# A decoder layer with experts: one row fetch per pass, eight row buffers, and gate and up weights as one piece

## The edit

- A row of `x2d` grows from 1026 to 2562 float32 words: residual (1024), normed row (512 words that hold 1024 bf16), gate row `gt2` (1024), two expert weights. The mixing stage writes the normed row there instead of to `h2d`, and one more DMA for each tile copies the sequence's gate row to its 128 rows.
- A pass fetches its rows with one indirect DMA instead of three, into one of eight buffers instead of five (residual) and four (normed row, gate row). The fetch for pass p+3 waits for the output rows of pass p-5; that of the residual before waited for those of pass p-2.
- Gate and up weights of a side are one tile of 8192 columns with one indirect DMA a pass; it is issued once the up product has been made.
- The store of pass p-3 is issued ahead of the row fetch for p+3.
- ScalarE squares the residual of pass p-2 ahead of the second silu of pass p.
- The zeroing of the row buffers is issued before the wait for the mixing stage's stores; the tables use another scratch tile, and the index of the gate row is no longer computed.

```diff
-    XW = 1026
+    XW = 2562
...
-        x2g = [rB.alloc(f"x2g{i}", [128, XW], F32) for i in range(5)]
-        Gg = [rB.alloc(f"Gg{i}", [128, D], F32) for i in range(4)]
+        row = [rB.alloc(f"row{i}", [128, XW], F32) for i in range(8)]
+        x2g = [r[:, 0:D] for r in row]
+        hg = [r[:, D:D + 512].bitcast(BF16) for r in row]
+        Gg = [r[:, 1536:1536 + D] for r in row]
+        wg2 = [r[:, 2560:2562] for r in row]
...
-                    e.dma_start(out=h2d[gt * 128:(gt + 1) * 128, :], in_=hb[hs][:]).then_inc(SEM[f"st_h2{hs}"], 16)
+                    e.dma_start(out=x2d[gt * 128:(gt + 1) * 128, D:D + 512].bitcast(BF16), in_=hb[hs][:]).then_inc(SEM[f"st_h2{hs}"], 16)
+                    e.dma_start(out=x2d[gt * 128:(gt + 1) * 128, 1536:1536 + D], in_=mod_scr[gt // NT:gt // NT + 1, 5 * D:6 * D].partition_broadcast(128)).then_inc(SEM["st_gate"], 16)
...
-            def load_h(p):
-                if p >= 4:
-                    e.wait_ge(SEM["m_xtr"], p - 3)
...
-            def load_x2(p):
-                if p >= 5:
-                    e.wait_ge(SEM["m_yo"], p - 4)
...
-            def load_g(p):
-                if p >= 4:
-                    e.wait_ge(SEM["m_y"], 2 * (p - 3))
...
+            def load_row(p):
+                if p >= 8:
+                    e.wait_ge(SEM["m_yo"], p - 7)
+                e.indirect_dma_start(out=row[p % 8][:], out_offset=None, in_=x2d, in_offset=bass.IndirectOffsetOnAxis(ap=gidx[:, p:p + 1], axis=0),
+                                     bounds_check=lim_tok, oob_is_err=False).then_inc(SEM[f"l_row{p % 8}"], 16)
...
             for p in range(NPASS + 3):
                 for x in range(2):
                     if p + 1 < NPASS:
-                        e.wait_ge(SEM["m_g"], 2 * p + x + 1)
-                        next_weight(0, x, p + 1)
                         e.wait_ge(SEM["m_u"], 2 * p + x + 1)
-                        next_weight(1, x, p + 1)
+                        next_weight(0, x, p + 1)
+                    if x == 0 and p >= 3:
+                        store(p - 3)
                     if x == 0 and p + 3 < NPASS:
-                        load_h(p + 3)
-                        load_x2(p + 3)
-                        load_g(p + 3)
-                if p >= 3:
-                    store(p - 3)
+                        load_row(p + 3)
                 if 1 <= p < NPASS:
                     e.wait_ge(SEM["m_dn"], 2 * p)
                     for x in range(2):
-                        next_weight(2, x, p)
+                        next_weight(1, x, p)
```

More of the change, by code:

```diff
@@ L108, in build_nc @@
     wsc_in = nc.dram_tensor("wsc_in", [len(WBLK), 128, 2048], BF16).ap()
-    wsc = [nc.dram_tensor(f"wsc_{w}", [NE * 128, 4096], BF16).ap() for w in "gud"]
+    wsc = [nc.dram_tensor("wsc_gu", [NE * 128, 8192], BF16).ap(), nc.dram_tensor("wsc_d", [NE * 128, 4096], BF16).ap()]
     od = nc.dram_tensor("od", [NTOK, D], BF16).ap()
     x2d = nc.dram_tensor("x2d", [NTOK, XW], F32).ap()
-    h2d = nc.dram_tensor("h2d", [NTOK, D], BF16).ap()
     tab = nc.dram_tensor("tab", [NP * RS + 128, 1], F32).ap()
@@ L191, in build_nc @@
         rB = Region(nc, OW0, SB_LIMIT, "B")
-        wg = [rB.alloc(f"wg{i}", [128, 4096], BF16) for i in range(2)]
-        wu = [rB.alloc(f"wu{i}", [128, 4096], BF16) for i in range(2)]
+        wgu = [rB.alloc(f"wgu{i}", [128, 8192], BF16) for i in range(2)]
         wd = [rB.alloc(f"wd{i}", [128, 4096], BF16) for i in range(2)]
-        hg = [rB.alloc(f"hg{i}", [128, D], BF16) for i in range(4)]
         xT = [rB.alloc(f"xT{i}", [128, 8, 128], BF16) for i in range(2)]
@@ L218, in build_nc @@
         mch = rB.alloc("mch", [128, (NP - 1) * NPASS], F32)[:]
-        bigt = Gg[0][:, 0:12 * NK]
+        bigt = mch[:, 0:12 * NK]
         idrow = tb[:, 0:128]
-        tokf = tb[:, 128:128 + NPASS]
-        tokg = tb[:, 256:256 + NPASS]
         ps = [st.enter_context(nc.psum_tensor(f"ps{i}", [128, 1024], F32)) for i in range(4)]
@@ L240, in build_nc @@
                "dve_mask", "dve_of", "dve_ss", "dve_osb", "dve_osw", "dve_res", "dve_d2", "dve_h2T", "dve_lgT", "dve_lg",
-               "dve_route", "dve_route1", "dve_route2", "dve_msum", "dve_idx", "dve_wab", "st_wab",
+               "dve_route", "dve_route1", "dve_route2", "dve_msum", "dve_idx", "dve_wab", "st_wab", "st_gate",
                "pool_ms", "pool_hb", "pool_rope", "pool_wob", "pool_h2", "mix_done")
@@ L1170, in mix_pool @@
                         ex, w = c // 3, c % 3
-                        e.dma_start(out=wsc[w][ex * 128:(ex + 1) * 128, :], in_=w_exp[ex, :, w * 4096:(w + 1) * 4096]).then_inc(SEM["l_wcast"], 16)
+                        dst = wsc[1][ex * 128:(ex + 1) * 128, :] if w == 2 else wsc[0][ex * 128:(ex + 1) * 128, w * 4096:(w + 1) * 4096]
+                        e.dma_start(out=dst, in_=w_exp[ex, :, w * 4096:(w + 1) * 4096]).then_inc(SEM["l_wcast"], 16)
                 elif k == "wob":
@@ L1301, in mix_sp @@
                     e.wait_ge(SEM["dve_wab"], 2 * (seq + 1))
-                    e.dma_start(out=x2d[seq * S:(seq + 1) * S, D:D + 2].rearrange("(t p) c -> p t c", p=128),
+                    e.dma_start(out=x2d[seq * S:(seq + 1) * S, 2560:2562].rearrange("(t p) c -> p t c", p=128),
                                 in_=wab[:, seq * NT:(seq + 1) * NT, :]).then_inc(SEM["st_wab"], 16)
-        signal("l_mc", "l_idrow", "m_chain", "m_rowq", "m_idT", "m_gidx", "m_gsel", "m_widx", "m_clr",
+        signal("l_mc", "l_idrow", "m_chain", "m_rowq", "m_idT", "m_gidx", "m_widx", "m_clr",
                "m_xtr", "m_xT", "m_g", "m_sg", "m_u", "m_av", "m_atr", "m_aT", "m_dn", "m_y", "m_z", "m_ss", "m_rs", "m_yo", "l_gfin")
-        signal(*[f"l_hg{i}" for i in range(4)], *[f"l_x2{i}" for i in range(5)], *[f"l_G{i}" for i in range(4)],
-               *[f"st_out{i}" for i in range(2)], *[f"l_w{w}{i}" for w in "gud" for i in range(2)], "l_wfirst0", "l_wfirst1")
+        signal(*[f"l_row{i}" for i in range(8)],
+               *[f"st_out{i}" for i in range(2)], *[f"l_w{w}{i}" for w in ("gu", "d") for i in range(2)], "l_wfirst0", "l_wfirst1")
         def after_mixing(e):
@@ L1326, in stored_mixing @@
             e.wait_ge(SEM["st_wab"], 16 * NSEQ)
+            e.wait_ge(SEM["st_gate"], 16 * NTT)
             e.wait_ge(SEM["l_wcast"], 16 * 3 * NE)
@@ L1331, in xtr @@
                 pv = bank(6).bitcast(BF16)
-                e.wait_ge(SEM[f"l_hg{p % 4}"], 16 * (p // 4 + 1))
+                e.wait_ge(SEM[f"l_row{p % 8}"], 16 * (p // 8 + 1))
                 if p >= 1:
@@ L1335, in xtr @@
                 for k in range(8):
-                    i_ = e.transpose(out=pv[:, k * 128:(k + 1) * 128], in_=hg[p % 4][:, k * 128:(k + 1) * 128], identity=ident_b[:])
+                    i_ = e.transpose(out=pv[:, k * 128:(k + 1) * 128], in_=hg[p % 8][:, k * 128:(k + 1) * 128], identity=ident_b[:])
                 i_.then_inc(SEM["m_xtr"], 1)
@@ L1343, in up @@
                 if p >= 1:
-                    e.wait_ge(SEM[f"l_wg{x}"], 16 * p)
+                    e.wait_ge(SEM[f"l_wgu{x}"], 16 * p)
                 else:
-                    e.wait_ge(SEM[f"l_wfirst{x}"], 48)
+                    e.wait_ge(SEM[f"l_wfirst{x}"], 32)
                 if p >= 1:
@@ L1349, in up @@
                 for k in range(8):
-                    i_ = e.matmul(bank(x), lhsT=xT[p % 2][:, k, :], rhs=wg[x][:, k * 512:(k + 1) * 512], start=(k == 0), stop=(k == 7))
+                    i_ = e.matmul(bank(x), lhsT=xT[p % 2][:, k, :], rhs=wgu[x][:, k * 512:(k + 1) * 512], start=(k == 0), stop=(k == 7))
                 i_.then_inc(SEM["m_g"], 1)
@@ L1353, in up @@
                     e.wait_ge(SEM["m_av"], n - 1)
-                if p >= 1:
-                    e.wait_ge(SEM[f"l_wu{x}"], 16 * p)
                 for k in range(8):
-                    i_ = e.matmul(bank(2 + x), lhsT=xT[p % 2][:, k, :], rhs=wu[x][:, k * 512:(k + 1) * 512], start=(k == 0), stop=(k == 7))
+                    i_ = e.matmul(bank(2 + x), lhsT=xT[p % 2][:, k, :], rhs=wgu[x][:, 4096 + k * 512:4096 + (k + 1) * 512], start=(k == 0), stop=(k == 7))
                 i_.then_inc(SEM["m_u"], 1)
@@ L1386, in moe_pe @@
             e.transpose(out=bank(0)[:, 0:128], in_=idrow, identity=ident_f[:]).then_inc(SEM["m_idT"], 1)
-            e.wait_ge(SEM["m_gsel"], 1)
+            e.wait_ge(SEM["m_gidx"], 1)
             xtr(0)
@@ L1426, in square @@
                     e.wait_ge(SEM["m_ss"], p)
-                e.activation(out=junk3[:], in_=x2g[p % 5][:, 0:D], func=AF.Square, scale=1.0 / 32, accum_out=stat[:, 12 + p % 2:13 + p % 2]).then_inc(SEM["m_ss"], 1)
+                e.activation(out=junk3[:], in_=x2g[p % 8], func=AF.Square, scale=1.0 / 32, accum_out=stat[:, 12 + p % 2:13 + p % 2]).then_inc(SEM["m_ss"], 1)
             after_mixing(e)
@@ L1437, in moe_act @@
                     xcopy(p + 1)
+                if p >= 2:
+                    square(p - 2)
                 if p < NPASS:
                     silu(p, 1)
-                if p >= 2:
```

(40 more changed lines are left out.)

1 line of the change is left out of this document (removed).

## What the kernel has to compute

```python
def reference(x, c, ...):
    mod = silu(c) @ w_ada + b_ada
    sh1, sc1, gt1, sh2, sc2, gt2 = [m[:, None, :] for m in split(mod, 6)]
    h = rmsnorm(x, g_mix) * (1 + sc1) + sh1
    mix = concat(diff_attention(h), swa_attention(h)) @ w_out
    x = x + gt1 * mix
    h2 = rmsnorm(x, g_ffn) * (1 + sc2) + sh2
    # hierarchical_moe: top-1 group of 4, top-2 experts of its 4
    y = 0
    for e in range(16):
        a = silu(h2 @ w_gate[e]) * (h2 @ w_up[e])
        y = y + combine[..., e:e + 1] * (a @ w_down[e])
    x = x + gt2 * y
    return rmsnorm(x, g_final)
```

## Baseline

| | us |
|---|---|
| median of 3 runs | 5572.32 |
| lowest and highest | 5468.63, 5583.30 |
| the profiled execution: time | 5479.01 |
| its span on the slowest core (core 7) | 5477.5 |
| spans of the eight cores | 5354.3 to 5477.5 |
| granted TensorE clock of the eight cores | 0.793 to 0.801 |
| busy on core 7: TensorE matmul | 3220.2 (59%) |
| VectorE | 2032.3 (37%) |
| ScalarE | 1652.3 (30%) |
| GpSimd | 1624.5 (30%) |

### Its profile

One profiled execution on the slowest core, in us unless ns is written; L12 is line 12 of the kernel. 1 busy time (PEld: TensorE's weight loads), 2 busy tenths in 40 slices (PEclk: granted clock), 3 DMA queues, 4 the chain that ended last, 5 costly groups with the idle time before them and its releaser, 6 DMA issues.

```text
span 5477.5 us, 78236 instructions; the slowest of 8 cores (5354.3 to 5477.5 us)
## 1 busy us (share of the span) xinstructions
PE 3220.2 (59%) x23017; PEld 1711.3 (31%) x23017; DVE 2032.3 (37%) x4983; ACT 1652.3 (30%) x2633; POOL 1624.5 (30%) x1376
## 2 busy tenths in 40 slices
PE   3668557775457773667754716455555445555555
PEld 0234334443334442344432402222222222222222
DVE  0236453554434543445544332222223222222323
ACT  0235544443534442444433401111111111111111
POOL 1213141222222221412211223343433333334343
PEclk7889788997778986789975958777777777777777
DMA  9434535434334445321112532342232344323210
GB/s 156 151 61 68 95 104 111 89 88 64 88 107 90 92 86 75 104 77 63 53 34 89 157 92 92 96 151 96 75 119 85 110 141 145 100 87 101 70 34 12
DMA packets 269006, 508.07 MB, mean 93 GB/s; under 512 B 136139, under 2 KB 153291, under 8 KB 251712
## 3 DMA queue, kind: packets, MB, share of 16 engines
q0 software_dynamic: 138240, 266.82, 20.5%
q1 hardware_dynamic: 130368, 236.23, 15.1%
HBM read 933.48 MB, written 168.76 MB: 201 GB/s over the span
## 4 chain that ended last, share of the span: by engine, by line
PE 29%; issue 16%; DVE 15%; another core or an unknown queue 14%; DMA 13%; ACT 6%; POOL 5%; DVEq 1%; SPq 1%; ACTq 0%; POOLq 0%
PE ps L682 6%; PE ps L757 4%; DMA B_wg<-wsc_g,B_widx 4%; PE ps L1380 3%; PE ps L714 2%; ACT A_pT L848 2%; PE ps L1350 2%; POOL A_h2f L1182 2%; DMA A_ot<-od 2%; PE ps L773 2%; PE ps L698 2%; PE ps L673 2%; PE ps L1357 2%; DVE B_tb L1531 1%
## 5 line engine op out<-in xcount | busy, mean ns | idle before, releaser
L1350 PE MATMUL ps<-B_wg,B_xT 128*128 128x512 bf16 x1392 | 467.1, 496 | 968.2 <-DMA B_wg<-wsc_g,B_widx 868.6
L848 ACT ACTIVATE A_pT<-ps 128x1024 bf16<-128x1024 f32 (+3 forms) x768 | 694.9, 914 | 560.7 <-PE ps L698 389.6
L1521 DVE SCALAR_TENSOR_TENSOR B_av<-ps,B_x2g,B_sg 128x512 bf16<-128x512 f32 x174 | 130.1, 748 | 1371.0 <-remote 844.8
L1413 ACT ACTIVATE B_sg<-ps 128x512 bf16<-128x512 f32 x174 | 103.9, 597 | 1659.8 <-PE ps L1350 1194.4
L1350 PEld LDWEIGHTS ps<-B_wg,B_xT 128*128 128x128 bf16 x1392 | 156.2, 117 | 1205.4 <-issue 1122.7
L682 PE MATMUL ps<-A_hT,A_wub 128*128 128x512 bf16 x1664 | 435.0, 408 | 155.4 <-DVE A_rt L1055 82.6
L714 PE MATMUL ps<-A_dv,A_pT 128*128 128x129 bf16 x4352 | 394.9, 235 | 111.1 <-DVE A_pT L1066 50.9
L1585 POOL DMA_INDIRECT B_x2g<-x2d,B_gidx x87 | 86.6, 996 | 1086.5 <-DVE B_yo L1554 1085.2
L1357 PE MATMUL ps<-B_wu,B_xT 128*128 128x512 bf16 x1392 | 373.8, 416 | 7.4 <-DMA B_wu<-wsc_u,B_widx 3.8
L714 PEld LDWEIGHTS ps<-A_dv,A_pT 128*128 128x128 bf16 x4352 | 303.7, 105 | 190.1 <-issue 137.7
L1380 PE MATMUL ps<-B_wd,B_aT 128*128 128x512 bf16 x1392 | 320.1, 384 | 27.2 <-DMA B_wd<-wsc_d,B_widx 20.5
(11 more groups left out here) (189 smaller groups left out, 5453.4 us busy)
## 6 DMA issues: line engine op xcount, KB each, us to landing
A_xs<-x SPq DMA_DIRECT2D x128, 512.0 KB, 4.4
x2d<-A_xs SPq DMA_DIRECT2D x64, 512.0 KB, 4.0
Ada_adst<-w_ada SPq DMA_DIRECT2D x12, 2048.0 KB, 9.4
A_wub<-wsc_in SPq DMA_DIRECT2D x32, 512.0 KB, 4.9
wsc_g<-w_exp POOLq DMA_DIRECT2D x16, 1024.0 KB
wsc_u<-w_exp POOLq DMA_DIRECT2D x16, 1024.0 KB
wsc_d<-w_exp POOLq DMA_DIRECT2D x16, 1024.0 KB
A_xs<-w_out SPq DMA_DIRECT2D x32, 512.0 KB, 4.5
```

Of the source, the lines that this page charges most:

```text
L848: e.activation(out=dst, in_=src, func=AF.Exp, scale=0.125).then_inc(SEM["act_pr"], 1)
L1350: i_ = e.matmul(bank(x), lhsT=xT[p % 2][:, k, :], rhs=wg[x][:, k * 512:(k + 1) * 512], start=(k == 0), stop=(k == 7))
```

## Forecast, written ahead of the run

TensorE was taken to bound a 15 us pass; 87 passes save about 880 us, copies cost 30, 5 to 10 come back: about 4620 us from the lowest time, 4720 from the median; forecast 4700 us, range 4540 to 4900.

## Timing with the edit

The edit saved 17.1% of the run time.

The kernel takes 4536.95 us as the median of four runs (4525.34 to 4543.75), against 5520.48 us before (four runs, 5463.83 to 5583.3). The ratio is 0.8293 (95% interval 0.8251 to 0.8335). A ratio is always taken against the kernel before on the same chip.

A forecast was written before the change was run, and what follows sets the result against it.

The forecast's parts named there:

- TensorE's wait for weights: Expert passes: TensorE waits 856.5 us in 76 for side-1 gate weights, issued behind GpSimd's residual fetch, which waits 1072.6 us.
- TensorE would then set the pace: Expert passes, with the wait gone: TensorE's products and transposes, 12.4 us, bound a pass.
- merging would be relief and not the path: GpSimd's queue: merged fetches and checks cut issues from ten to six a pass, about 1.3 us each, without setting the time.
- eight row buffers: GpSimd's row fetch for pass p+3 waits for output of p-5 instead of p-2, removing this wait and most of TensorE's.
- 2.6 us of stalls: Each expert pass: 1.8 us from 6 us stalls in each of about 26 weight reloads, and 0.8 us for late checks.
- the prediction's own sum from the lowest time before: Whole kernel: from 5469 us, passes save about 880 us, copies cost 30, changeover returns 5 to 10; about 4620 us.
- The gate-row copies: Mixing stage: 64 copies of 0.5 MB each, put at a cost of 30 us in all.
- The 5 to 10 us that were to come back in the changeover: Changeover from mixing stage to expert passes: 5 to 10 us regained against the 30 us of the gate-row copies.
- The way to a slower kernel that the prediction named: SyncE's queue: 64 gate copies ahead of tile loads hold the output projection 15 us each, 960 us; slower, chance 0.02.

## Afterwards

### Why the prediction was right, and where it missed

**The main cause.** The kernel became 17% faster (ratio 0.8293) because a loop closed through three in-order queues was cut. GpSimd issued the residual fetch of pass p+3 only when VectorE had written the output rows of pass p-2; VectorE reached these only behind the gating of pass p-1, so behind TensorE's down product; and the weight checks that TensorE needed for its next side (a check is the transfer that is issued for a weight tile in every pass and moves nothing when the expert stays) stood behind that fetch. One turn took about 24 us, of which TensorE worked 13. The change cuts it twice, through eight buffers and through an earlier place of the final norm. With both undone in the changed kernel, and all the rest kept (merged fetches and weights, the store ahead of the fetch), the time was 5402 to 5471 us (ratio 0.9945, interval 0.9894 to 0.9995): the gain is gone. With either of the two alone most of it is there: eight buffers of each kind in the kernel before gave 4670 us and the changed kernel with only five row buffers gave 4712 us, on a chip where the kernel before takes 5374 us at best; the earlier norm alone in the kernel before gave 4878 us, where it takes 5422 us.

**What was right.** The prediction said that TensorE's wait for weights was really GpSimd's wait for output rows; that buffers deep enough would remove it; that TensorE would then set the pace; and that merging would be relief and not the path. The first two are borne out by deep buffers alone (ratio 0.8638; no wait for output rows is left ahead of the row fetch). For the third, TensorE is busy 877 of 1000 us of passes in the changed kernel, where it was busy 526, and waits 91 us for side weights instead of 857. For the fourth, merged fetches and weights without the two cuts of the loop gave 0.9945, and deep buffers without merging four fifths of the gain.

**The step that missed: "eight row buffers" as the one thing that opens the loop.** The prediction passed over the moved final norm in VectorE's loop. For the forecast it made little difference, since the buffers suffice: with them in place the old order costs at most 33 us of the expert part (1202 against 1169 us as the median of the cores). But by the prediction's reasoning the changed kernel with five buffers would have kept the wait and nearly the old time (5300 to 5500 us were expected), and it took 4712 us. Nor were eight needed: six gave 0.8282 against 0.8293, since the sixth makes the fetch wait for nothing that the store ahead of it doesn't already wait for.

**The sizes.** The forecast was 4700 us, the median 4536.95 us, 3 us under the lower end of the range. A pass was put at 15 us, 12.4 us of products and transposes and 2.6 us of stalls. The products held: TensorE is busy 877 of 1000 us, 12.1 us of a pass of 13.8 us on the slowest core. The stalls were put too high. TensorE was idle 125 us before the three groups of products, 1.4 us a pass: a wait for side weights lasted 3.5 us on average (90.9 us in 26 waits), where 6 us had been taken.

Of the 163 us between 4700 and 4537 us, 80 us are the margin between the prediction's own sum from the lowest time before (about 4620 us; its terms give 4609 to 4614) and the forecast. That sum takes 849 us off; the profiled executions differ by 935.5 us on their slowest cores. Their passes save 1010 us, where 880 were forecast, and 74 us are lost ahead of them, where 20 to 25 were forecast. Too little in the passes and too little ahead of them offset each other in part, and that is luck.

**The gate-row copies** were put at 30 us. The passes start 55 us later than before (3312 against 3257 us, median of the cores; on one and the same chip 3272 us with six row buffers against 3238 us in the kernel before with deep buffers, 34 us). With the same copies issued in the attention stage, so not right ahead of the load of the next attention-output tile, they start 47 us earlier than in the changed kernel with six buffers on the same chip, and the whole is 42 us faster at its best (4423.34 against 4465.72 us). The 5 to 10 us that were to come back in the changeover are not clear: from the last product of the mixing stage to the first gate product it took 98 us against 103 us on that chip, and 106 against 99 us in the profiled executions of the changed kernel and the kernel before. The cost is their place in the queue and not their 32 MB. The way to a slower kernel that the prediction named went by this very mechanism, with a size of 15 us for each copy; measured, it is less than one.

**What merging is good for.** With deep buffers and three fetches GpSimd had ten transfers to issue a pass. On one core (core 1, clock 0.95) they took up 97% of its time and bound a pass at 14.2 us; on another with a clock of 0.84 TensorE was as full. With one fetch and one piece of weights a side there are six issues, and under the same order a pass took 13.8 us as the median of the cores. Merging was worth 0.6% while the loop was closed. Once it was open, the expert part went from 1256 to 1191 us as the median of cores 0 to 3, and from 1306 to 1202 us over all eight, on two chips. On cores 4 to 7 of the kernel with deep buffers neither engine was full, so the cause of their larger gain stays open.

### What to carry to other kernels

A wait for data can be a wait for a buffer in another queue: follow the late transfer back to its issue, and look at what stood ahead of that issue. Where the way leads round to the waiting engine, the time is the loop's; count its links in pass numbers (which pass's result does this wait need, and behind which pass's work is it produced), cut the cheapest, and check whether the same instruction stream has another wait for that very count, since more depth buys nothing beyond it. Then count the issues of the queue that was held up, for they can become the next bound, and put new copies where no load stands right behind them.

### What the runs showed of the hardware

- An indirect DMA occupies GpSimd for about 1.0 us (median of the 344 weight issues on one core of the changed kernel; the shortest 0.99 us, the longest 2.04 us) and the next starts 0.27 us later at the earliest, whether it moves two megabytes of weights or, with all indices out of bounds, nothing. With ten a pass GpSimd was full to 97% at 14.2 us a pass. The Trainium skill, "DMA: Bandwidth & Descriptors", section "SWDGE vs HWDGE vs iDMA", says that GpSimd builds the descriptors of such transfers in software; these rows agree. Its subsection "Issuing engines are not separate DMA queues" says that issuing from several engines saves only a time that is usually small beside the transfer; against this the measurement decides: six of the ten are weight checks, which mostly moved nothing, and on that core the issues bound the pass.
- A check that moved nothing released TensorE 4.4 us after GpSimd had issued it (4037.1 to 4041.5 us) when the fetch of a pass's rows, up to 1.3 MB, stood ahead of it in the queue.
- Eight products of 128x512 took 3.2 to 3.6 us after a pause of 10 to 16 us (3.57 us where the granted clock was 0.50 throughout) and 1.89 us at 1.00; the mean granted clock of the passes rose from 0.77 to 0.95.
- The load of a 0.25 MB tile landed after 6.3 us instead of 3.2 us (medians of 64) when a copy of 0.5 MB stood right ahead of it in SyncE's queue, and after 3.7 us with the copies issued elsewhere.
